# Router logits made per token tile inside the second output projection, block comparisons in one operation, index products in two halves

### Which function is being tuned?

```python
x = x + memory_cross_attention(...)          # ends in o @ w_o: the second output projection
xt = rms_norm(x, norm_ffn)                   # [1024, 1024]
g_prob = softmax(xt @ w_group + b_group)     # 4 group logits
g_p, g_i = top_k(g_prob, 1)
e_logits = xt @ w_expert + b_expert          # 32 expert logits; the 8 of the best group are kept
e_p, e_i = top_k(softmax(e_logits), 2)
gates = g_p * e_p / sum(e_p)
counts = bincount(eid, length=32)
padded = (counts + 127) // 128 * 128         # each expert's rows in blocks of 128
row_tok = full(n_rows, T).at[dest].set(tok_s)  # which token each row of each block takes
# then per block: (silu(xb @ w_gate) * (xb @ w_up)) @ w_down, added back by row_tok
```

### What does the change do?

In the second output projection the router's weights and bias are loaded at the stage's start, and TensorE makes a tile's 36 logits straight into token order (tokens as the loaded weights), two tiles behind the products; VectorE adds the bias into a tile `logit` that outlives the stage. The logits of the last two tiles come after the last turn. The router's own weight load, logit products, turns and evacuation go. The seven comparisons of counts with multiples of 128 are one operation against limits that GpSimd makes. One-hot tiles and index products are in two halves of 8, with a one-column copy on VectorE that signals each half.

```diff
@@ -1707,6 +1707,11 @@
         ring = st.sbuf(f"{name}_scaled", [P, 2, D])
         gain = st.sbuf(f"{name}_gain", [P, D])
         stat = st.sbuf(f"{name}_stat", [P, TT, 4])
+        if not first:
+            wr = st.sbuf("router_w", [P, KT, ROUTES])
+            bias = st.sbuf("router_b", [P, ROUTES])
+            lb = st.psum("logits", [P, HALF])
+            route_in, logits_made, logits_out = st.sem("route_in"), st.sem("logits_made"), st.sem("logits_out")
         if first:
...
                 else:
+                    sp.dma_start(wr[:, :, :], k.w["router_w"].rearrange("(k p) n -> p k n", p=P)).then_inc(route_in, 16)
+                    sp.dma_start(bias[:, :], k.w["router_b"][0:1, :].partition_broadcast(P)).then_inc(route_in, 16)
...
                     dve.tensor_tensor(tile[1][:, t % 2].bitcast(F32R), tokens(t), tile[0][:, t % 2], ALU.subtract).then_inc(t_low, 1)
+
+                def logits_evacuated(t):
+                    dve.wait_ge(logits_made, t + 1)
+                    dve.tensor_tensor(k.logit[:, t, :], lb[:, t * ROUTES:(t + 1) * ROUTES], bias[:, :], ALU.add)\
+                        .then_inc(logits_out, 1)
 
...
 
+                    if not first and t >= 2:
+                        logits_evacuated(t - 2)
+                if not first:
+                    for t in range(TT - 2, TT):
+                        logits_evacuated(t)
+
...
+                def logits(t):
+                    if t == 0:
+                        pe.wait_ge(route_in, 32)
+                    else:
+                        pe.wait_ge(logits_out, t)
+                    pe.wait_ge(placed, 2 * t + 2)
+                    for c in range(KT):
+                        last = pe.matmul(lb[:, t * ROUTES:(t + 1) * ROUTES], tokens(t)[:, c, :], wr[:, c, :],
+                                         start=(c == 0), stop=(c == KT - 1))
+                    last.then_inc(logits_made, 1)
+
                 def turn(t):
                     pe.wait_ge(scaled, t + 1)
...
+                    if not first and t >= 2:
+                        logits(t - 2)
                     if t >= 1:
                         turn(t - 1)
                 turn(TT - 1)
+                if not first:
+                    for t in range(TT - 2, TT):
+                        logits(t)
 
...
@@ -2183,14 +2217,12 @@
 
 
     with k.stage() as st:
-        logitT = st.sbuf("logit_turned", [ROUTES, S])
-        wr = st.sbuf("router_w", [P, KT, ROUTES])
-        bias = st.sbuf("router_b", [P, ROUTES])
         const = st.sbuf("route_const", [P, 2 * P + TT])
         tri, counting, token = const[:, 0:P], const[:, P:2 * P], const[:, 2 * P:]
         numbers = counting[:, 0:EXPERTS]
         ones = st.sbuf("ones", [P, P])
-        logit = st.sbuf("logit", [P, TT, ROUTES])
+        logit = k.logit
+        limits = st.sbuf("block_limits", [P, TT - 1])
         gp = st.sbuf("group_p", [P, TT, GROUPS])
         g1 = st.sbuf("group_tmp", [P, TT, GROUPS])
         pick = st.sbuf("pick", [P, TT, GROUP_E, GROUPS])
...
                 pool.memset(zrow[:, :], 0.0).then_inc(filled, 1)
+                pool.wait_ge(const_in, 16)
+                pool.tensor_scalar(limits[:, :], counting[:, 1:TT], float(BLOCK), None, ALU.mult).then_inc(filled, 1)
...
-                for h in range(2):
-                    act.wait_ge(halved, h + 1)
-                    act.activation(logitT[:, h * HALF:(h + 1) * HALF], tb[h][0:ROUTES, :], ACT.Copy).then_inc(copied, 1)
...
             def _(pe):
-                pe.wait_ge(wr_in, 16)
-                for h in range(2):
-                    for c in range(KT):
-                        last = pe.matmul(tb[h][0:ROUTES, :], wr[:, c, :], k.yT[:, c, h * HALF:(h + 1) * HALF],
-                                         start=(c == 0), stop=(c == KT - 1))
-                    last.then_inc(halved, 1)
-                for t in range(TT):
-                    if t % 4 == 0:
-                        pe.wait_ge(copied, t // 4 + 1)
-                    last = pe.transpose(lb[:, t * ROUTES:(t + 1) * ROUTES], logitT[:, t * P:(t + 1) * P],
-                                        k.ident[0:ROUTES, 0:ROUTES])
...
 
-                pe.wait_ge(placed, 1)
                 for i in range(TOP_K * TT):
+                    if i % TT == 0:
+                        pe.wait_ge(placed, i // TT + 1)
...
                     dve.wait_ge(step, n.up())
 
-                dve.wait_ge(const_in, 32)
-                dve.wait_ge(product, 1)
-                dve.tensor_tensor(logit[:, :, :], lb[:, 0:TT * ROUTES].rearrange("p (t n) -> p t n", n=ROUTES),
-                                  broadcast(bias[:, :], 1, TT), ALU.add).then_inc(step, 1)
-                dve.wait_ge(step, n.up())
-
+                dve.wait_ge(const_in, 16)
...
                     dve.wait_ge(step, n.up())
 
                 dve.wait_ge(ranked, 2)
-                dve.wait_ge(filled, 2)
-                for j in range(1, TT):
-                    dve.tensor_scalar(more[:, :, j - 1], cb[:, 0:EXPERTS], float(BLOCK * j), None, ALU.is_gt).then_inc(step, 1)
-                    n.up()
-                dve.wait_ge(step, n.n)
+                dve.wait_ge(filled, 3)
+                dve.tensor_tensor(more[:, :, 0:TT - 1], broadcast(cb[:, 0:EXPERTS], 2, TT - 1), broadcast(limits[:, :], 1, EXPERTS),
+                                  ALU.is_gt).then_inc(step, 1)
...
                 n.up()
                 dve.wait_ge(step, n.up())
                 for j in range(TOP_K):
-                    part = block_hot[:, j * TT:(j + 1) * TT, :]
+                    mine = slice(j * TT, (j + 1) * TT)
+                    part = block_hot[:, mine, :]
                     dve.tensor_tensor(part, part, broadcast(token, 2, BLOCKS), ALU.mult).then_inc(step, 1)
                     n.up()
-                dve.wait_ge(step, n.n)
-                dve.tensor_tensor(row_hot[:, :, :], broadcast(row_of, 2, BLOCK), broadcast(counting, 1, TOP_K * TT),
-                                  ALU.is_equal).then_inc(placed, 1)
+                    dve.tensor_tensor(row_hot[:, mine, :], broadcast(row_of[:, mine], 2, BLOCK), broadcast(counting, 1, TT),
+                                      ALU.is_equal).then_inc(step, 1)
+                    dve.wait_ge(step, n.up())
+                    dve.tensor_copy(unused[:, 0:1], pair_sum[:, 0:1]).then_inc(placed, 1)
 
...
             memory_attention(k)
+        k.logit = sbuf("logit", [P, TT, ROUTES])
```

More of the change, by code:

```diff
@@ L2215, in router @@
         block_hot = st.sbuf("block_hot", [P, TOP_K * TT, BLOCKS])
-        tb = [st.psum(f"logit_half{i}", [P, HALF]) for i in range(2)]
-        lb = st.psum("logits", [P, HALF])
         rb = st.psum("ranks", [P, HALF])
@@ L2220, in router @@
         ib = st.psum("index_bank", [P, HALF])
[L2221 to L2224, removed]
+        const_in = st.sem("route_const_in")
+        filled, ranked, exped, step, shifted, marked, placed, listed = (st.sem(n) for n in
+            "filled ranked exped route_step shifted marked placed listed".split())
         gmax, gsum, gbest, gprob, emax, esum, pair_sum, unused = (s[:, i, :] for i in range(8))
@@ L2233, in _ @@
             def _(sp):
-                sp.dma_start(wr[:, :, :], k.w["router_w"].rearrange("(k p) n -> p k n", p=P)).then_inc(wr_in, 16)
-                sp.dma_start(bias[:, :], k.w["router_b"][0:1, :].partition_broadcast(P)).then_inc(const_in, 16)
                 sp.dma_start(const[:, :], k.w["route_const"]).then_inc(const_in, 16)
@@ L2256, in _ @@
             def _(pe):
-                pe.wait_ge(wr_in, 16)
-                for h in range(2):
-                    for c in range(KT):
-                        last = pe.matmul(tb[h][0:ROUTES, :], wr[:, c, :], k.yT[:, c, h * HALF:(h + 1) * HALF],
-                                         start=(c == 0), stop=(c == KT - 1))
-                    last.then_inc(halved, 1)
-                for t in range(TT):
-                    if t % 4 == 0:
-                        pe.wait_ge(copied, t // 4 + 1)
-                    last = pe.transpose(lb[:, t * ROUTES:(t + 1) * ROUTES], logitT[:, t * P:(t + 1) * P],
-                                        k.ident[0:ROUTES, 0:ROUTES])
-                last.then_inc(product, 1)
                 pe.wait_ge(filled, 1)
```

### What does the profiler show before the change?

How to read it: one execution, slowest core, us unless ns; L and a number is a source line. 1 busy time by engine, 2 the same in 40 slices (tenths; PEclk the granted TensorE clock), 3 DMA queues, 4 the chain that set the end, 5 groups by cost and what they waited for, 6 DMA issues and landing times. The chain is left out here.

```text
span 1691.1 us, 22965 instructions
## 1 busy us (share of the span) xinstructions
PE 1470.8 (87%) x8562; PEld 1206.3 (71%) x8562; DVE 1096.2 (65%) x1722; ACT 793.1 (47%) x1239; POOL 192.4 (11%) x149
## 2 busy tenths in 40 slices
PE   4988997869994998999989845999999999999960
PEld 3878885857672787987978715887788778777740
DVE  4324637788666754521663346889888988988947
ACT  4110004357782433411452204777777777777722
POOL 0000001110004310000000000112112112211103
PEclk9999999879995999999999966999999999999985
DMA  5112002323100402500701134999999999999937
GB/s 195 51 60 88 4 1 36 77 100 145 45 4 31 172 1 75 174 1 0 298 14 50 50 107 180 394 397 401 397 396 400 399 397 398 400 397 397 400 116 300
DMA packets 136335, 319.15 MB, mean 189 GB/s; under 512 B 8824, under 2 KB 27064, under 8 KB 135856
## 3 DMA queue, kind: packets, MB, share of 16 engines
q1 hardware_dynamic: 128512, 290.22, 45.9%
q0 software_dynamic: 7744, 27.86, 4.7%
HBM read 281.62 MB, written 35.85 MB: 188 GB/s over the span
## 5 line engine op out<-in xcount | busy, mean ns | idle before, releaser
L2583 DVE TENSOR_TENSOR gate_low<-raw_gate,gate_high 128x2048 fp32r<-128x2048 f32 x64 | 143.8, 2289 | 39.3 <-ACT gate_high L2542 39.3
L2583 DVE TENSOR_TENSOR down_low<-yT,down_high 128x2048 fp32r<-128x2048 f32 x64 | 143.8, 2289 | 31.2 <-ACT down_high L2542 31.2
L2542 ACT ACTIVATE down_high<-yT 128x2048 fp32r<-128x2048 f32 x64 | 119.1, 1909 | 82.0 <-DMA yT<-in_expert_w_down 82.0
L2542 ACT ACTIVATE gate_high<-raw_gate 128x2048 fp32r<-128x2048 f32 x64 | 119.0, 1908 | 74.1 <-DMA raw_gate<-in_expert_w_gu 43.4
L2583 DVE TENSOR_TENSOR up_low<-raw_up,up_high 128x2048 fp32r<-128x2048 f32 x64 | 143.6, 2287 | 1.2 <-ACT up_high L2542 1.1
L2542 ACT ACTIVATE up_high<-raw_up 128x2048 fp32r<-128x2048 f32 x64 | 119.0, 1908 | 22.3 <-DMA raw_up<-in_expert_w_gu 22.3
L96 PE MATMUL gate_bank<-gate_high,block_high 128*128 128x512 f32 x256 | 104.3, 407 | 14.7 <-DVE block_low L2589 14.7
L96 PE MATMUL down_bank<-down_high,hidden_high 128*128 128x512 f32 x256 | 103.4, 404 | 7.1 <-DVE down_low L2583 7.1
L96 PE MATMUL up_bank<-up_high,block_high 128*128 128x512 f32 x256 | 102.9, 402 | 0.0
L98 PE MATMUL gate_bank<-gate_high,block_low 128*128 128x512 f32 x256 | 101.4, 396 | 0.0
L97 PE MATMUL gate_bank<-gate_low,block_high 128*128 128x512 f32 x256 | 101.1, 395 | 0.0
(11 more groups left out here) (446 smaller groups left out, 3586.4 us busy)
## 6 DMA issues: line engine op xcount, KB each, us to landing
raw_gate<-in_expert_w_gu SPq DMA_DIRECT2D x32, 2048.0 KB, 11.8
raw_up<-in_expert_w_gu SPq DMA_DIRECT2D x32, 2048.0 KB, 11.0
yT<-in_expert_w_down SPq DMA_DIRECT2D x32, 2048.0 KB, 11.8
y_dram<-yT SPq DMA_DIRECT2D x32, 512.0 KB, 11.3
y_dram<-y_zero SPq DMA_DIRECT2D x1, 8192.0 KB, 34.2
mix_chunks<-in_w_in SPq DMA_DIRECT2D x3, 2048.0 KB, 7.8
mix_out_weights<-in_xattn_w_kv SPq DMA_DIRECT2D x6, 1024.0 KB, 6.0
yT<-in_x SPq DMA_DIRECT2D x8, 512.0 KB, 5.3
```

The costliest lines, as they stand in the source:

```text
L2542: act.activation(half_of(k.parts[part][0], half).bitcast(F32R), half_of(k.raw[part], half), ACT.Copy)\
L2583: dve.tensor_tensor(half_of(k.parts[part][1], half).bitcast(F32R), half_of(k.raw[part], half), half_of(k.parts[part][0], half), ALU.subtra ...
```

### What were the times without the change?

| what | value |
|---|---|
| median of 3 runs | 1692.28 us (1692.18 to 1693.05) |
| profiled execution, its time / its span | 1692.93 us / 1691.1 us |
| TensorE, VectorE, ScalarE, GpSimd busy | 87%, 65%, 47%, 11% |
| mean granted TensorE clock | 0.936 |
| last product of the projection begins | 965.50 us |
| turn of the last tile begins on TensorE | 969.81 us |
| routing begins on VectorE (`L2305`, group maximum) | 994.08 us |
| indices copied out (`L2444`) | 1028.26 us |
| router_w, route_const: from issue to landing | 2.5 us, 3.3 us |
| granted clock from 981 to 992 us / from 1006 to 1029 us | 1.00 / 0.50 |

### Did it help?

The edit hardly moved the run time (-0.34%).

The changed kernel takes 1685.96 us (median of 10 runs, 1684.22 to 1694.51); the kernel before, run beside it, 1693.12 us (median of 10, 1691.54 to 1695.33). The ratio is 0.9966, with a 95% interval of 0.9955 to 0.9977: faster by 3.9 to 7.6 us. The profiled execution took 1684.22 us, the fastest of the ten.

The account below looks back on a forecast made before the run. Bounds: TensorE in the second output projection (74.00 us), then one chain from the last turned tile to the first expert. Gains of 5.4 + 0.4 + 1.5 = 7.3 us led to 1685.2 us, range 1682.6 to 1688.8.

Parts of the forecast that it names:

- Its terms: From the second output projection to the index products: gains of 5.4 us until routing starts, 0.4 comparisons, 1.5 earlier products; sum 7.3.
- Five tiles exposed in the projection: In the second output projection, logits of tiles 0 to 4 fall among full TensorE work, adding 9.4 us.
- tile 5: In the second output projection, this tile's logits, 1.7 to 2.1 us, hide while the last tile is normalised.
- The price of one of the logits' TensorE instructions at full clock: In the projection, 0.108 us (index product) to 0.129 us (turns) each; 16 per tile, so 1.7 to 2.1 us, say 1.9.
- Tail and constants: Behind the last turn: tiles 6 and 7 at 1.9 us each, stage switch some 0.8, constants 3.3, before routing starts.
- Comparisons and halves: In routing, one comparison for seven gains 0.4 us; index products starting on the first half of row_hot gain 1.5 us.
- The expert stage only shifts: Behind the indices, the expert stage begins when they are there and should only shift; no gain or loss of its own.
- its strongest danger: Logit instructions between the projection's products take 0.22 us each even at full clock: 11 us more, time about 1696.

### Why was the prediction right, and which steps were off?

The prediction was 1685.2 us with a range of 1682.6 to 1688.8 and a chance of 0.83 for faster by over 0.2%. Measured were 1685.96 us against 1693.12, ratio 0.9966 (0.9955 to 0.9977). The sum held; a condition under it had not been seen. Its terms make 7.3 us; taken from 1692.28 us they give 1685.0, so 0.2 us of the forecast stands under no term. In the profiled pair the same stretch gained 9.1 us, and by the ratio of all runs the kernel gained 5.8. That the medians' 7.2 us meet the 7.3 so closely is in part luck.

**The main cause.** The router's logits no longer have a stretch of their own behind the projection, with a wait for their weights and a slow clock. Five of the eight tiles' logits run among the projection's dense products, one more while the last tile is normalised, and only two behind the last turn (a turn is a transposition on TensorE); in the profiled execution all ran at full clock. From the last tile's scaling to the routing it was 25.6 us and is 9.6; the projection grew by 8.8. That is 7.2 us of the 9.1 by which this part is shorter in the profiles. Rows of the kernel before:

```profile
969.78 0.32 SPq L1748 DMA_DIRECT2D xn_dram<-xa_out_scaled  x1
...
975.88 0.19 PEld L2260 LDWEIGHTS logit_half<-yT,router_w 128*36 128x36 f32 x2 [5.21 <-DMA router_w<-in_router_w]
...
992.28 0.32 PEld L2266 LDWEIGHTS logits<-ident,logit_turned 36*128 36x128 f32 x4 [0.84 <-issue]
```

Of the 7.2 us, 4.9 lie in the logits themselves. Before, they took 18.2 us from the first product to the routing (975.88 to 994.08), 2.7 of them because the first 5 us ran at half clock: 32 products of 0.43 us are 13.8 us, and they took 16.5. In the change they cost 8.8 us in the projection and 4.5 behind its last turn. The other 2.3 us lie around them: 7.4 us before from the last scaling to the first product, 5.1 in the change ahead of the two tiles' products and behind them. The wait for the weights is gone, 2.5 us: with only their load moved to the projection's start the 25.6 us became 23.1, and the kernel took 0.9985 of the time before (0.9974 to 0.9996). But 2.2 us for the constants, which the logits used to hide, have taken its place. A wait for a store went too. Before, the store of the last scaled tile was issued at 969.78 and landed 2.6 us later, and the next stage, which waits for it, began at 973.33. ScalarE's last copy had ended at 971.6, so that the store held the stage back by 0.9 us, an estimate with 0.8 us for the switch. In the change the last two tiles' logits run while the store lands. The forecast did not name this.

The place decides what the new products cost. With them left in the router's stage, TensorE stayed at half clock for all of their 27.4 us, and the kernel took 1.0055 of the time before (1.0035 to 1.0074). With all of them put behind the last turn in the projection's own stage, weights loaded early, they again took 27.4 us and the kernel 1.0028 (1.0008 to 1.0048). Among the projection's products a tile costs 1.87 us, eight tiles 15.0. So this form pays in this place only. The old form, with the 36 weight columns loaded and the tokens moving, was not tried inside the projection.

**Five tiles exposed in the projection, 9.4 us.** The forecast said that TensorE is full there, so that the products hide nothing but tile 5. Measured 8.8: 1.76 us a tile where 1.9 was put. Right in kind. The price of one of the logits' TensorE instructions at full clock, bounded by 0.108 (half of the index product's 0.216) and 0.129 (the turns), came out at 0.117. The Trainium skill, page "TensorE: Matmul & The Clock Gate", section "LDWEIGHTS (loading the stationary operand)", has the time of a load follow the number of loaded columns; an estimate by its figure is 128 / 1.2 = 107 ns here. The trace comes near that at full clock, with 0.117 us each for 36 moving columns; at half clock it has twice that, 0.214, and there the measurement decides.

**Tail and constants.** Two tiles of 1.9 us, a stage switch of 0.8 and 3.3 us for the constants were forecast, 10.8 us from the last scaling to the routing; measured were 9.6. The constants landed in 2.1 us: they no longer stand behind the weights and the bias in the queue. This term was 1.2 us too large. The Trainium skill, "DMA: Bandwidth & Descriptors", section "Anatomy of one DMA — SWDGE (gpsimd) path", puts the fixed cost of a transfer that GpSimd issues at about 2.0 us. This one is issued by SyncE, and its 2.1 us in all for 132 KB lie near that.

**Comparisons and halves, 0.4 + 1.5 us.** The seven comparisons made one and the index products begun on the first half of their tiles: both right. From routing to the indices it was 34.18 us before, 32.30 after, and 32.31 with this part of the change alone; the comparisons end 0.40 us sooner, which leaves 1.5 for the halves. The index products ran on without a pause over both halves, since the second half's tiles were ready at 1014.4 with the first half's products still running to about 1016.3. The time of the whole kernel with this part alone was 0.9987 (0.9977 to 0.9997) of before, and with the logits' move alone 0.9979 (0.9967 to 0.9991); their product is the change's 0.9966.

**The expert stage only shifts.** The part behind the indices took 662.8 us before and 662.0 in the change; in the eight profiles it lies anywhere from 662.0 to 666.1. So no gain or loss there can be told from noise.

**What was not seen.** The tail's two tiles were priced at full clock because the last turn had it. That is no given. With the logits moved and the router's second part as before, so with the same instructions up to there, the clock fell after 1.3 us of idle TensorE ahead of the last turn, the two tiles took 3.5 us each, and the stretch from the last scaling to the routing was 4.1 us longer than in the change's profile. That idle time is not the only candidate: since its last 512-column product TensorE had run only narrow products and a turn, and no run separates the two. The forecast named as its strongest danger that these products cost 0.22 us each even at full clock; that fell, but at half clock they do cost 0.214, and what kept that from all eight tiles is where they stand. The forecast had no term for the clock behind the last turn.

**Profile and median.** The profiled pair shows 9.1 us, the medians 7.2, the ratio 5.8 with 3.9 to 7.6. The profile was of the fastest run of ten. With the logits' move alone the ratio is worth 3.6 us; its profile, with the fallen clock, shows 3.1, where full clock would have given 7.2. So the 7.2 us above are what the profiled execution gained, and a typical one may gain less. Falls of the clock in the tail, worth 4 us each, would fit the change's wide spread (1684.2 to 1694.5). They are not its only source: over the profiles of the eight kernels of this study the part ahead of the projection varied by 5.9 us and that behind the indices by 4.2. And the change's four slowest runs had a mean granted clock of 0.929 or 0.930 over the whole kernel, the other six 0.932 to 0.939. A tail of 9 us at half clock would lower that mean by 0.003, an estimate, so more than the tail differs between most of them. With TensorE's gap filled by six products that nobody reads, the runs lay within 1684.8 to 1686.5, which fits, but they were timed apart from the change's, and the intervals overlap. This split stays open.

### What carries over to other kernels?

Before narrow products (many weight loads, few moving columns) are given a place, price them at half clock where they stand alone, and count on full clock only among dense wide products: here the same 128 instructions cost 15 us in one place and 27.4 in two others. Moving work into a stage where the engine is already full hides next to none of it (0.1 us of a tile's 1.87); the gain comes from what goes away around it, here the wait for the weights, the slow clock and the wait for a store. Where products wait for tiles that are built just ahead of them, building the tiles in two halves lets the products start on the first, worth 1.5 us here.

### What did the runs show of the hardware that was not expected?

In these traces TensorE busy without a pause did not by itself bring the full clock back. (Moving columns are those of the operand that is not loaded as weights.) From the same start at 975.88 us and the same half clock, products of 512 moving columns had the granted clock at 1.00 (2.4 GHz) from 981 us, and products of 36 moving columns behind 128-column loads stayed at 0.50 (1.2 GHz) for 27 us. The Trainium skill, "TensorE: Matmul & The Clock Gate", Part 1, has the gate follow how busy the engine has recently been, and says that whatever is issued after the warm-up runs at 2.4 GHz whatever the number of matmuls. The trace differs for these products, PE and PEld both being busy for the whole of each window, and the measurement decides.

Nor did half clock show at once when dense work ended: the last turn behind 3.3 us of near idleness still ran in 0.86 us for eight in the kernel before, and in 0.90 where the eight tiles' logits followed, with the clock falling right behind it. With the logits' move alone it had fallen ahead of the turn, after a gap of only 1.3 us (1.57 us for eight). The changed kernel, the same in its instructions up to there and with the same gap, kept full clock through the turn (0.86 us) and the two tiles' narrow products behind it.
